# Six block borders of a two-model kernel: the addition to x, its normalising and its turning done by token block, with the two dense layers written out

**Profile.** How to read it: one execution, slowest core, us unless ns; L and a number is a source line. 1 busy time by engine, 2 the same in 40 slices (tenths; PEclk the granted TensorE clock), 3 DMA queues, 4 the chain that set the end, 5 groups by cost and what they waited for, 6 DMA issues and landing times.

```text
span 2461.9 us, 30021 instructions
## 1 busy us (share of the span) xinstructions
PE 2201.7 (89%) x12309; PEld 1537.8 (62%) x12309; DVE 936.5 (38%) x1219; ACT 718.7 (29%) x898; POOL 68.0 (3%) x78
## 2 busy tenths in 40 slices
PE   8869999998766999999789989779998998887998
PEld 6553433332654434333279977669997997776998
DVE  4740000000673000000155558544545555854554
ACT  4621000000461000000143344433334334444332
POOL 2000000000000000000010002000000000200000
PEclk9979999999887999999989989879999999988999
DMA  7189999999529999999955544044554554404551
GB/s 261 36 348 419 424 425 424 423 424 422 198 83 380 424 425 424 424 424 425 406 166 188 182 129 138 11 140 154 188 171 155 188 182 137 138 2 137 186 181 59
DMA packets 194674, 618.53 MB, mean 251 GB/s; under 512 B 10360, under 2 KB 119040, under 8 KB 145408
## 3 DMA queue, kind: packets, MB, share of 16 engines
q1 hardware_dynamic: 192416, 612.01, 65.3%
q0 software_dynamic: 2144, 4.94, 0.8%
HBM read 615.86 MB, written 1.05 MB: 251 GB/s over the span
## 4 chain that ended last, share of the span: by engine, by line
PE 72%; DMA 12%; DVE 8%; ACT 3%; DVEq 3%; issue 2%; SPq 0%; ACTq 0%
PE W L1758 19%; PE W L1920 7%; PE W L1922 7%; PE W L1921 7%; DMA moe_own<-in_moe_w 5%; DMA moe_split<-in_moe_w 5%; PE acc L1648 4%; PE acc L1649 4%; PE acc L1652 4%; PE W L1613 4%; PE W L1614 4%; PE W L1615 4%; PE W L1742 2%; DMA moe_xt<-in_moe_w 2%; PE acc L1751 2%
## 5 line engine op out<-in xcount | busy, mean ns | idle before, releaser
L998 DVE TENSOR_TENSOR w_lo<-raw,w_hi 128x2048 fp32r<-128x2048 f32 (+2 forms) x216 | 466.6, 2163 | 471.8 <-ACT w_hi L645 470.4
L645 ACT ACTIVATE w_hi<-raw 128x2048 fp32r<-128x2048 f32 (+2 forms) x216 | 382.2, 1772 | 594.1 <-PE W L1922 320.4
L1920 PE MATMUL W<-xT_hi,w_hi 128*128 128x256 f32 x1408 | 401.0, 285 | 7.6 <-DVE xT_lo L1018 7.6
L1922 PE MATMUL W<-xT_hi,w_lo 128*128 128x256 f32 x1408 | 400.5, 284 | 0.0
L1921 PE MATMUL W<-xT_lo,w_hi 128*128 128x256 f32 x1408 | 400.4, 284 | 0.0
L1249 DVE TENSOR_TENSOR hid<-W,hid 128x512 f32<-128x512 f32 x32 | 22.1, 691 | 736.6 <-PE W L1758 736.6
L1920 PEld LDWEIGHTS W<-xT_hi,w_hi 128*128 128x128 f32 x1408 | 270.2, 192 | 10.3 <-DVE xT_lo L1018 8.8
L1921 PEld LDWEIGHTS W<-xT_lo,w_hi 128*128 128x128 f32 x1408 | 270.1, 192 | 1.6
L1922 PEld LDWEIGHTS W<-xT_hi,w_lo 128*128 128x128 f32 x1408 | 270.1, 192 | 0.0
L1613 PE MATMUL W<-w_hi,xT_hi 128*128 128x474 f32 (+1 forms) x400 | 154.9, 387 | 10.1 <-DVE w_lo L998 4.8
L1758 PE MATMUL W<-moe_split,xe 128*64 128x512 f32 x672 | 153.1, 597 | 9.4 <-DMA moe_split<-in_moe_w 7.8
(11 more groups left out here) (346 smaller groups left out, 2677.2 us busy)
## 6 DMA issues: line engine op xcount, KB each, us to landing
moe_own<-in_moe_w SPq DMA_DIRECT2D x120, 1024.0 KB, 26.2
moe_split<-in_moe_w SPq DMA_DIRECT2D x120, 1024.0 KB, 26.3
raw<-in_moe_w SPq DMA_DIRECT2D x108, 1024.0 KB, 26.0
raw<-in_ffn_w_gate SPq DMA_DIRECT2D x44, 1024.0 KB, 5.3
raw<-in_ffn_w_up SPq DMA_DIRECT2D x44, 1024.0 KB, 5.3
raw<-in_ffn_w_down SPq DMA_DIRECT2D x44, 1024.0 KB, 5.0
moe_xt<-in_moe_w SPq DMA_DIRECT2D x36, 1024.0 KB, 26.1
raw<-in_w_in SPq DMA_DIRECT2D x32, 948.0 KB, 4.9
```

What stands on the lines that cost most here:

```text
L645: s.activation(w_hi[split_slot(c)][:, 0:cols], raw[slot_of(c)][:, 0:cols], ACT.Copy).then_inc(hi_ready, 1)
L998: v.tensor_tensor(w_lo[split_slot(c)][:, 0:cols], raw[slot_of(c)][:, 0:cols], w_hi[split_slot(c)][:, 0:cols].bitcast(F32), ALU.subtract).t ...
L1920: t.matmul(out, hi, xT_hi[:, kc, :], start=(kc == 0), stop=False)
L1922: return t.matmul(out, lo, xT_hi[:, kc, :], start=False, stop=(kc == KC - 1))
```

**Starting point.**

| | us |
|---|---|
| median of three runs | 2459.74 |
| profiled execution, its own time | 2463.5 |
| its span | 2461.9 |
| TensorE matmuls busy | 2201.7 (89%) |
| VectorE busy | 936.5 (38%) |
| ScalarE busy | 718.7 (29%) |

**Reference program.**

```python
SEQ, D_MODEL, DEPTH, D_FF = 256, 1024, 2, 2816

def rms_norm(x, g):
    xf = x.astype(jnp.float32)
    y = xf * lax.rsqrt(jnp.mean(xf * xf, axis=-1, keepdims=True) + RMS_EPS)
    return (y * g.astype(jnp.float32)).astype(x.dtype)

def swiglu(x, w_gate, w_up, w_down):
    return (jax.nn.silu(x @ w_gate) * (x @ w_up)) @ w_down

def second_block(x, ...):
    h = x
    for l in range(DEPTH):
        h = h + 0.5 * swiglu(rms_norm(h, ffn1_norm[l]), ffn1_w_gate[l], ffn1_w_up[l], ffn1_w_down[l])
        h = h + hybrid_mixer(rms_norm(h, mix_norm[l]), w_in[l], ...)   # projection, three attentions, projection
        h = h + 0.5 * swiglu(rms_norm(h, ffn2_norm[l]), ffn2_w_gate[l], ffn2_w_up[l], ffn2_w_down[l])
    return h
```

**Change tried.** In the second model only. (1) The last chunk of each block multiplies token block 0 first and signals it (`acc0`); x of block 0 is added while TensorE works on block 1. (2) Ahead of a mixer TensorE turns x itself, unscaled, block 0 in the middle of the last chunk and block 1 after the first half of the projection of block 0; the gain goes on in `xT`, and one over the root is applied where the projection leaves PSUM. (3) Ahead of a feed-forward block the squares are divided between ScalarE and VectorE, and x is turned by a matmul with a diagonal matrix that holds one over the root (`inv_root`), in place of scaling and a transpose. (4) A dummy root (`root_table`) stands earlier in ScalarE's order, and the splits of the chunks around a border stand in a new order. (5) The loop over the two layers is written out on every engine; the final store is cut in two, by token block.

```diff
+        def turned_block(b, kc):
+            return (W, acc)[b][:, kc // 2, P * (kc % 2):P * (kc % 2 + 1)]
+        def turned_pair(kc):
+            return W[:, kc // 2, SEQ * (kc % 2):SEQ * (kc % 2 + 1)]
...
+            rows_out = out.rearrange("a (b p) d -> p (a b) d", p=P)
+            sp.wait_ge(rm["x0"], 1 + 3 * DEPTH)
+            sp.dma_start(rows_out[:, 0, :], x[:, 0, :]).then_inc(stored, 16)
             sp.wait_ge(x_ready, X_LAYERS + 3 * DEPTH)
-            sp.dma_start(out.rearrange("a (b p) d -> p (a b) d", p=P), x[:]).then_inc(stored, 16)
-            sp.wait_ge(stored, 16)
+            sp.dma_start(rows_out[:, 1, :], x[:, 1, :]).then_inc(stored, 16)
+            sp.wait_ge(stored, 32)
...
+            def turned(call, gain, b):
+                for q in range(4):
+                    act.wait_ge(xt_ps, turned_already(call) + 4 * b + q + 1)
+                    for kc in (2 * q, 2 * q + 1):
+                        last = s.activation(xT_hi[:, kc, b * P:(b + 1) * P], turned_block(b, kc), ACT.Copy, scale=gain(kc))
+                    last.then_inc(xt_hi_s, 1)
+            def scaled(call, gain):
+                for q in range(4):
+                    act.wait_ge(xt_ps, turned_already(call) + q + 1)
+                    for kc in (2 * q, 2 * q + 1):
+                        last = s.activation(xT_hi[:, kc, :], turned_pair(kc), ACT.Copy, scale=gain(kc))
                     last.then_inc(xt_hi_s, 1)
...
-            def rms(call):
+            def root_table():
+                s.activation(std[:, 0:1], onec[:], ACT.Sqrt)
+            def rms(call, at0, gain):
+                own = slice(0, 512)
+                act.wait_ge(rm["x0"], (call + 1).v)
+                s.activation(xn[:, 0, own], x[:, 0, own], ACT.Square, scale=D ** -0.5, accum_out=squares[:, 0:1])
+                act.drain()
+                act.wait_ge(rm["ssd"], at0.times(2).v + 1)
+                s.activation(std[:, 0:1], squares[:, 0:1], ACT.Sqrt, bias=squares[:, 1:2]).then_inc(rm["std"], 1)
+                act.wait_ge(rm["x1a"], (call + 1).v)
+                s.activation(xn[:, 1, own], x[:, 1, own], ACT.Square, scale=D ** -0.5, accum_out=squares[:, 2:3])
+                act.drain()
+                act.wait_ge(rm["ssd"], at0.times(2).v + 2)
+                s.activation(std[:, 1:2], squares[:, 2:3], ACT.Sqrt, bias=squares[:, 3:4]).then_inc(rm["std"], 1)
+                scaled(N(4 + 4 * (call.base // 3) + (0, 1, 3)[call.base % 3]), gain)
+            def mean_squares(call):
                 act.wait_ge(x_ready, (call + X_LAYERS).v)
-                s.activation(xn[:, 0, :], x[:, 0, :], ACT.Square, accum_out=std[:, 0:1])
-                act.drain().then_inc(rm["ssa"], 1)
-                act.wait_ge(rm["ssd"], (call + 1).v)
-                s.activation(std[:], std[:], ACT.Sqrt, bias=rmeps[:], scale=1.0 / D).then_inc(rm["std"], 1)
-                act.wait_ge(rm["rs"], (call + 1).v)
-                s.activation(xn[:, 0, :], x[:, 0, :], ACT.Copy, scale=rstd[:, 0:1]).then_inc(rm["xa"], 1)
+                for b in range(TB):
+                    s.activation(sq[:, b, :], x[:, b, :], ACT.Square, scale=D ** -0.5, accum_out=squares[:, b:b + 1])
+                act.drain()
+                s.activation(std[:], squares[:, 0:TB], ACT.Sqrt, bias=rmeps[:]).then_inc(rm["std"], 1)
...
                     split(c + (2 * j + 3), 4 * IN_COLS if 2 * j + 3 < 16 else D)
                     act.wait_ge(used, (c + (2 * j + 2)).v)
+                    if j == 0:
+                        act.wait_ge(rm["rs"], l + 1)
                     s.activation(proj[:, 0, IN_COLS * j:IN_COLS * (j + 1)], W[:, (2 * j) % 4, 0:IN_COLS],
-                                 ACT.Copy).then_inc(tm_act, 1)
+                                 ACT.Copy, scale=rstd[:, 0:1]).then_inc(tm_act, 1)
...
                                  ACT.Copy).then_inc(mx["te"], 1)
                 transposed(N(6, (l, 4)))
-                for k in range(KC):
+                root_table()
+                for k in range(KC - 1):
                     split(c0 + (C_MIX_OUT + k + AHEAD), D if k + AHEAD < KC else SLOT)
...
-                rms(N(0, (l, 3)))
-                transposed(N(4, (l, 4)), gain_of("ffn1_norm_2", l))
+                rms(N(0, (l, 3)), N(0, (l, 2)), gain_of("ffn1_norm_2", l))
+                split(c0 + (AHEAD - 1))
                 ffn(c0 + C_FFN1, False)
-                rms(N(1, (l, 3)))
-                transposed(N(5, (l, 4)), gain_of("mix_norm_2", l))
+                for b in range(TB):
+                    turned(N(5, (l, 4)), gain_of("mix_norm_2", l), b)
+                split(c0 + (C_FFN1 + FF_CHUNKS - 1 + AHEAD))
+                mean_squares(N(1, (l, 3)))
                 mixer(l, c0)
-                rms(N(2, (l, 3)))
-                transposed(N(7, (l, 4)), gain_of("ffn2_norm_2", l))
+                rms(N(2, (l, 3)), N(1, (l, 2)), gain_of("ffn2_norm_2", l))
+                split(c0 + (C_MIX_OUT + KC - 1 + AHEAD))
                 ffn(c0 + C_FFN2, True)
-                with act.If(l < DEPTH - 1):
-                    for k in range(AHEAD):
+                if l < DEPTH - 1:
+                    root_table()
+                    for k in range(AHEAD - 1):
                         split(c0 + (LAYER_CHUNKS + k))
...
+            def turned(call, gain, b):
+                for q in range(4):
+                    dve.wait_ge(xt_hi_s, turned_already(call) + 4 * b + q + 1)
+                    for kc in (2 * q, 2 * q + 1):
+                        tok = slice(b * P, (b + 1) * P)
+                        last = v.scalar_tensor_tensor(xT_lo[:, kc, tok], turned_block(b, kc), gain(kc), xT_hi[:, kc, tok].bitcast(F32),
+                                                      ALU.mult, ALU.subtract)
...
-            def rms(call):
-                dve.wait_ge(x_ready, (call + X_LAYERS).v)
-                v.tensor_tensor_reduce(xn[:, 1, :], x[:, 1, :], x[:, 1, :], 1.0, 0.0, ALU.mult, ALU.add, std[:, 1:2])
+            def add_first(call, scale):
+                dve.wait_ge(rm["acc0"], call.v)
+                v.scalar_tensor_tensor(x[:, 0, :], acc[:, 0:2, :].rearrange("p a n -> p (a n)"), scale, x[:, 0, :], ALU.mult, ALU.add)
+                v.drain().then_inc(rm["x0"], 1)
+            def add_second(count, scale):
+                dve.wait_ge(used, count.v)
+                v.scalar_tensor_tensor(x[:, 1, 0:512], acc[:, 2, :], scale, x[:, 1, 0:512], ALU.mult, ALU.add)
+                v.drain().then_inc(rm["x1a"], 1)
+                v.scalar_tensor_tensor(x[:, 1, 512:], acc[:, 3, :], scale, x[:, 1, 512:], ALU.mult, ALU.add)
+                v.drain().then_inc(x_ready, 1)
+            def square_half(b):
+                v.tensor_tensor_reduce(xn[:, b, 512:], x[:, b, 512:], x[:, b, 512:], 1.0 / D, RMS_EPS, ALU.mult, ALU.add,
+                                       squares[:, 2 * b + 1:2 * b + 2])
                 v.drain().then_inc(rm["ssd"], 1)
-                dve.wait_ge(rm["std"], (call + 1).v)
-                v.reciprocal(rstd[:], std[:])
+            def reciprocal_root(count, blocks):
+                dve.wait_ge(rm["std"], count)
+                v.reciprocal(rstd[:, blocks], std[:, blocks])
                 v.drain().then_inc(rm["rs"], 1)
-                v.tensor_scalar(xn[:, 1, :], x[:, 1, :], rstd[:, 1:2], None, ALU.mult).then_inc(rm["xd"], 1)
-            def add_to_x(count, scale):
-                dve.wait_ge(used, count.v)
-                for b in range(TB):
-                    v.scalar_tensor_tensor(x[:, b, :], acc[:, 2 * b:2 * b + 2, :].rearrange("p a n -> p (a n)"), scale,
-                                           x[:, b, :], ALU.mult, ALU.add)
-                v.drain().then_inc(x_ready, 1)
+            def inverse_root(count, b, signal):
+                dve.wait_ge(rm["std"], count)
+                v.reciprocal(rstd[:, b:b + 1], std[:, b:b + 1])
+                v.drain()
+                v.tensor_scalar(inv_root[:, b, :], ident[:], rstd[:, b:b + 1], None, ALU.mult).then_inc(signal, 1)
+            def rms(call, gain, second=None, between=None):
+                if second is None:
+                    dve.wait_ge(x_ready, (call + X_LAYERS).v)
+                square_half(0)
+                if second is not None:
+                    second()
+                inverse_root(root_count(call), 0, rm["xa"])
+                square_half(1)
+                inverse_root(root_count(call) + 1, 1, rm["xd"])
+                if between is not None:
+                    between()
+                scaled(N(4 + 4 * (call.base // 3) + (0, 1, 3)[call.base % 3]), gain)
...
-                    v.tensor_copy(proj[:, 1, IN_COLS * j:IN_COLS * (j + 1)], W[:, (2 * j + 1) % 4, 0:IN_COLS]).then_inc(tm_dve, 1)
+                    v.tensor_scalar(proj[:, 1, IN_COLS * j:IN_COLS * (j + 1)], W[:, (2 * j + 1) % 4, 0:IN_COLS], rstd[:, 1:2], None,
+                                    ALU.mult).then_inc(tm_dve, 1)
```

(167 more changed lines are left out.)

60 lines of the change are left out of this document (26 added, 34 removed).

**Forecast.** TensorE was taken to set the time, stopping at block borders for a serial chain. Gains of 16 + 10 + 6.5 + 1 + 1.5 = 35 us gave a forecast of 2425 us, between 2411 and 2439 us.

**Effect.** The kernel now needs 1.6% less time.

The kernel after took 2422.45 us, the median of four runs (2416.67 to 2426.17), where the kernel before took 2462.12 us on the same chip (2458.31 to 2465.64): a ratio of 0.9841, 95% interval 0.9825 to 0.9858. The forecast was 2425 us. The profiled execution took 2426.17 us, with a span of 2424.5 us. The four runs stand in two pairs, 2416.67 and 2418.91 us and 2425.99 and 2426.17 us, so the median lies between them and the profile belongs to the upper pair.

A forecast was written before the change was run, and what follows sets the result against it.

The forecast's parts named there:

- the serial chain at the borders of the blocks: Between feed-forward and mixer blocks TensorE stops for addition to x, squares, root, scaling and turning; shortening this gains 35 us.
- the end: After the last block, half the store leaves early and the last addition is halved: 1.5 us gained.
- The border ahead of a mixer: Nothing waits for the root and block 0's projection covers block 1's turn: 12.4 us becomes about 4.5, 8 us each.
- The border ahead of feed-forward: The root stays on the path and the turn becomes fp32 matmuls: 8.4 us of 13.4, 5 us each for two.
- the one of layer 1: Feed-forward border where layer 1 begins, 14.3 us before with two table loads: 6.5 us gained.
- the first border: The second model's first feed-forward border, which has no addition to overlap: 1 us gained.
- the turn by fp32 matmuls: Ahead of feed-forward, sixteen of 128 columns take about 5.7 us against 3.36, or about half if the clock stays up.
- The early load of the root's table: At the borders, the 1.28 us table load before the root is done ahead; no separate size given.
- Scaling passes dropped for a diagonal: At the borders, the change drops the scaling passes, counted within the border gains; no separate size given.
- Nothing for the written-out layers: Writing out the loop over layers adds instructions but no work: given no gain.
- The feared way to slower: Weight splits pushed behind turning work make TensorE wait some 8 us in each of six blocks, 48 us: 2473 us; slower 0.03.

**Why the prediction was right in the total, and where its terms were off.**

The main cause of the 39.7 us is what the forecast named: the serial chain at the borders of the blocks left TensorE's path. By the profiles the borders and the end took 82.8 us before and 42.5 us after. The half at the mixers is shown by a run: with the old border put back ahead of the mixers alone the kernel took 2441.8 us, 19.3 us more. What that run keeps is the feed-forward side: in its profile the feed-forward borders and the end are 17.7 us shorter than in the old kernel with only its loop written out (2452.8 us). It is only 11.0 us faster than that one, since it also carries the shifted tiles of the last point below. The overlap of one token block's addition with the other's matmuls carries some 10 to 13 us of both: without it the kernel took 2435.0 us. What the division of the squares between two engines and the new order of the splits bring was not measured alone.

Point by point:

- **The border ahead of a mixer, 8 us each, was too little.** The forecast left 4.5 us of 12.4; 2.1 us were left, the two turns alone, which makes 10.3 us each by the profile. The projection starts as soon as the last chunk ends.
- **The border ahead of feed-forward, 8.4 us left of 13.4, held, but two of its parts were misjudged.** It measured 7.7 and 9.3 us, and the one of layer 1 gained 6.2 us where 6.5 were forecast; the first border gained 1.5 against 1, the end 2.2 against 1.5. But with the loop alone written out the old kernel already gained 1.8 of those 6.2 us and 1.1 of those 1.5. And the turn by fp32 matmuls, 5.46 us at the last border, met the estimate of 5.7 at the low clock by luck. The estimate took 1.06 us for a matmul of 256 columns and one of 128 together, but in the kernel before that is the longer one alone, which stands as two in the trace, and the two together come every 1.28 us:

```profile
2171.97 1.06 PE L1983 MATMUL acc<-tri,nlf_wide 128*128 128x256 f32 x2
2172.82 0.64 PE L1984 MATMUL acc<-tri,nlf_wide 128*128 128x128 f32 x2
2173.25 1.06 PE L1983 MATMUL acc<-tri,nlf_wide 128*128 128x256 f32 x2
```

By these rows the turn takes some 6.8 us at the low clock. At the first border, at a granted clock of 0.56, it took 6.60 us; at the last one the clock was 0.52 up to 2228.8 us and 1.00 from there; at full clock the turn took 3.84 us.

- **The early load of the root's table as a part of that gain: wrong.** Without it the kernel took 2418.9 us and its borders kept their lengths, since the load of 1.28 us fits beside the addition of block 1. The Trainium skill, "ScalarE: Activation LUTs", section "What ACT_TABLE_LOAD costs", gives about 1283 ns for a load and 2.66 us with a drain; the trace agrees with the first, 1283 ns each, and at these borders even that cost nothing.
- **Scaling passes dropped for a diagonal: the borders did not gain by it, the blocks behind them did.** With scaling and transposes put back the kernel took 2421.6 us. By the profiles its borders were 2.3 us shorter in all, and its feed-forward blocks 4.7 us longer in all, because in three of the four the first matmuls then ran at a granted clock of 0.50, which is 1.2 GHz. So the diagonal brings some 2.4 us. The Trainium skill, "TensorE: Matmul & The Clock Gate", section "What's actually happening", says that the clock gate was measured at two settings only, which its table gives as 1.2 and 2.4 GHz; the gate matmuls here stand about 0.21 or 0.12 us apart and agree.
- **Nothing for the written-out layers: wrong.** The forecast held that they add instructions but no work. Alone they made the old kernel 8.6 us faster. Some 4 us lay at the borders, 1.1 at the first and 1.8 where layer 1 begins: the looped kernel loads ScalarE's tables 41 times and the written-out one 38 times, and two of the three loads that went, 1.28 us each, stood in the chain at those two borders, where no addition hid them. Some 7 us lay in one mixer, whose attention no longer ran at half clock. That this part belongs to the loop is not shown: a still looped kernel with shifted tiles had no slow mixer either, and the kernel after has one in its profile.
- **What the forecast did not see at all: the new 16-byte tile.** It takes 32 bytes and shifts the tiles behind it. With the squares kept in a dead tile, and the rest of the change as it is, the kernel took 2409.5 us, 13.0 us less. The shift accounts for about 10 of them: about 6 us in the first model, whose expert phase loads its weights more slowly (421 against 424 GB/s, x ready for the second model at 1241.4 against 1235.1 us), and some 4 us in the down projections (264 matmuls in each of four blocks, 0.004 us later each). An unused tile of 16 bytes, added to the kernel before and nothing else, showed the same two, 421 GB/s and 0.004 us, and made it 4.3 us slower though neither of its mixers was long. The rest fits the mixer at half clock, some 7 us, which the profile of the kernel after has and that of the kernel with the dead tile has not.

The feared way to slower, weight splits pushed behind the turning work, did not come: the feed-forward blocks took 188.5 to 190.9 us, turning and slower down projections included, and 188.5 to 190.0 before.

So it is partly luck that the total came so near, 35 us forecast against 39.7. By the profiles the borders and the end gained 40.3 us, the mixers 4.6 us more than forecast. Leaving the slower down projections out, the blocks gained some 7 us, which the forecast did not have; undoing the diagonal alone took 4.7 us of such gain away. The shift, which it did not have either, took some 10 us back.

**What to carry to other kernels.**

Look at each border for the last wait of the bottleneck engine, and move work behind matmuls that do not need it: a factor for each row can go on after the matmul, a transpose can stand inside the next block. Taking work off an engine beside that chain, like the early load of the root's table here, gives nothing; two loads of the same 1.28 us that stood in the chain, and that went when the loop was written out, gave 1.1 and 1.8 us at their borders. And compare stretches that the change was not to touch: a new small tile ahead of large buffers cost some 10 us, and putting it into a dead one cost nothing.

**What I had not expected of the hardware.**

- **Addresses.** Tiles shifted by 32 bytes, on either program, made matmuls whose weights come from them stand 0.233 us apart instead of 0.229; shifted by 64 bytes 0.228. The expert phase's transfers, of which 120 in 384 go into shifted buffers, ran at 421 GB/s instead of 424, after a shift of 32 or of 64 bytes. Which boundary those transfers want was not tried further.
- **The granted clock decides 7 to 9 us in a mixer.** The end of the attention takes about 82 us from projection to output matmul or about 91, with 0.50 to 0.58 granted over some 25 us of it. It was layer 0 in both profiles of the kernel before, layer 1 in the kernel after and in the one without the early load, and neither in the other seven profiles. What tips it stays open.
- **A longer turn can pay.** Sixteen fp32 matmuls took 3.84 to 6.60 us where sixteen transposes took 3.4 to 4.0, and the next blocks more than made it up by starting at full clock: 4.7 us less there, 2.3 us more at the borders.
- **Writing a loop out can remove table loads.** Alone it took three of ScalarE's 41 loads away, and two of them had stood in the chain that TensorE waits for.
